# Two of four token tiles sent densely through all 16384 experts, their gate matrix built on chip from one-hots that VectorE makes

## The chip, the cores and the metric

One core of a Trainium2 chip. The metric is the device time of one execution in microseconds (us), the median of several runs; the time before is 3477.59 us (3 runs, 3471.19 to 3479.91). PE is TensorE (the matmul engine; PEld its weight loads), DVE VectorE, ACT ScalarE, POOL GpSimd, SP SyncE. All data are float32.

## The reference

A two-layer encoder trunk on 512 tokens of width 1024 (four tiles of 128 tokens). Each layer mixes tokens with four groups of attention heads, and then adds an expert stage. Of that stage this matters:

```python
def peer_ffn(h, w_q, sub_keys, u_tab, v_tab):
    qry = (hf @ w_q).reshape(t, 8, 2, 128)
    sc = einsum('thcd,hcnd->thcn', qry, sub_keys)        # 8 heads x 2 lists of 128 keys
    s1, i1 = top_k(sc[:, :, 0], 16); s2, i2 = top_k(sc[:, :, 1], 16)
    cand = s1[..., :, None] + s2[..., None, :]           # 256 sums a head
    best, sel = top_k(cand, 16)                          # 16 experts of 16384 a head
    eidx = i1 * 128 + i2 at sel;  gate = softmax(best)
    a = gelu(einsum('chkd,cd->chk', u_tab[eidx], x))     # 128 experts a token
    out = einsum('chk,chkd->cd', gate * a, v_tab[eidx])
```

Each of the 512 tokens uses 128 rows of the tables U and V, whose rows have 1024 elements each. One layer's U and V have 64 MiB (67 MB) each.

## The kernel before, in words

The program writes out the instructions of each engine in order; engines wait for each other with semaphores alone. What sets the order are the lists by which each engine puts its side work between rows of the expert stage (`before_row` and `after_row`, lines 1352, 679 and 891), and the list of PSUM jobs (line 127).

**The start of a layer.** SP loads w_in, masks, gains and latent weights (lines 374 to 384); VectorE waits for all of those at line 1053 and goes on at 1054. PE multiplies by w_in (line 494), then the attention heads follow, w_out (628), and the first tile's queries (646, turned at 655). w_in's first chunk for the next layer is loaded in the middle of the expert stage (line 412), since its place in WB is free by then. The rotary table ROPE is loaded once (line 368).

**The expert stage** (lines 735 to 751 for PE, 935 to 953 for ACT, 1408 to 1424 for VectorE, 446 to 457 for POOL) goes in 512 *rows*. Row (t, s) takes, for each of the 128 tokens of tile t, its s-th expert:

1. POOL gathers 128 rows of the joint table [U, V], 8 KB for each partition, by an indirect DMA into a ring of 6 buffers, from row 128 on 8 (line 454). It waits until the buffer's last row has been worked off.
2. VectorE multiplies U's half by the token and sums it (line 1418): the *row product*.
3. ACT makes gelu (939), times the gate (945), and spreads the weight over a diagonal (951).
4. PE multiplies V's half by this diagonal, two matmuls of 512 columns, summed in PSUM over the tile (746). For 24 rows a layer (every third of 24 to 95) VectorE adds the row to X itself (1349).

A float32 matmul shows in the trace as two passes, each a LDWEIGHTS and a MATMUL of the same shape.

**Routing** (`route_steps`, line 1229) is VectorE's alone: 21 steps that find, in 16 lists of 128 scores, the 16 largest (1242 to 1259), their sums (1262), the 16 largest of 256 sums (1269 to 1277), the positions (1281 to 1285), and the keys behind them by comparison with a 16-long iota (1288 to 1296), then the experts' numbers (1299, 1307) and the best sums less the first (1308); `gates` (1317) makes the softmax. For tile 0 it is done in two parts (heads 0 and 1, then the rest) around the first rows; the steps of tile 1 stand one before each of rows 94 to 114, those of tiles 2 and 3 before every fourth row of the tile ahead. Queries of tiles 1 to 3 (line 665, 16 of 8 matmuls with 384 columns) are made by PE in quarters behind rows 22 to 85, and their w_q chunks come by SP (line 409). Key scores are made at 636.

At a tile's end VectorE adds PSUM to X (1338, 1339); at the layer's end a memset (1424) opens the next layer.

Of the kernel before, what the change touches and what calls it, by code (L numbers as in the profile page):

```python
# [25 lines left out]
P = 128  # L26
# [21 lines left out]
ROWS = NT * SLOTS  # L48
R, R_FIRST = 8, 6
# [4 lines left out]
ROUTES = NT + 1  # L54
EARLY = QB // 2


def ring_plan():

    order, place, before, last = list(range(R_FIRST)), [], [], {}  # L60
    for n in range(ROWS):
        if n == SLOTS:
            order = list(range(R_FIRST, R)) + order
        b = order.pop(0)
        order.append(b)
        place.append(b)
        before.append(last.get(b))
        last[b] = n
    return place, before


def on_dve(n):

    return 24 <= n < 96 and n % 3 == 0
# [4 lines left out]
DVE_LAG = 3  # L79
RING_AT, ROW_BEFORE = ring_plan()  # L80
RING_USES = [RING_AT.count(b) for b in range(R)]
RING_USE = [RING_AT[:n + 1].count(RING_AT[n]) for n in range(ROWS)]

# [43 lines left out]
def psum_jobs():  # L127
# [38 lines left out]
    for i in range(HC):  # L166
        jobs.append((("qry", i), "ACT"))
    return jobs
# [31 lines left out]
def trunk(nc, x, w_in, w_out, w_q, w_uq, w_ukv, subk, peer_uv, g_mix, g_ffn, g_group, g_final, g_c, g_qk,  # L200
          sink, rope, rope_m, masks, out):
    with ExitStack() as ctx:
# [11 lines left out]
        QRY = sb("QRY", [P, HC, SEQ])  # L214
        SH = sb("SH", [P, NT * ZW + 3 * NT * SEQ])
# [8 lines left out]
        IOTI = sb("IOTI", [P, TOPK], I32)  # L224
        IOT = sb("IOT", [P, TOPK])
# [13 lines left out]
        QT, KT = QK[:, 0:2, :], QK[:, 2:4, :]  # L239
        hflat = H[:].rearrange("p t d -> p (t d)")  # L240
# [7 lines left out]
        qflat = QRY[:].rearrange("p a s -> p (a s)")  # L248
# [20 lines left out]
        SPARE = shared(2 * D)  # L269
        DIAG = shared(NDIAG * P).rearrange("p (n m) -> p n m", n=NDIAG)  # L270
# [3 lines left out]
        work = [shared(HC * PK), shared(HC * PK)]  # L274
        REST = work[0].rearrange("p (a n) -> p a n", a=HC)
        SUMS = work[1].rearrange("p (h n) -> p h n", h=PH)
        ONE = [w.rearrange("p (h k a) -> p h k a", h=PH, k=TOPK) for w in work]
# [5 lines left out]
        EIDX = shared(SLOTS)  # L283
        IDX = [shared(SLOTS).bitcast(I32) for _ in range(2)]
        GE = shared(SLOTS).rearrange("p (h k) -> p h k", h=PH)
# [4 lines left out]
        assert place[0] <= NT * ZW + 3 * NT * SEQ  # L290

# [8 lines left out]
        RING += [SPARE, QK[:].rearrange("p a s -> p (a s)"), scr[:, 0:2 * D], scr[:, 2 * D:4 * D]]  # L300
        OUT = BK[:, 7, :].rearrange("p (t n) -> p t n", t=NT)
        SC = BK[:, 0:4, :].rearrange("p b (a n) -> p (b a) n", n=PK)
        YV = [BK[:, 6:8, :], BK[:, 4:6, :]]


        ld_x, ld_const = [sem(f"ld_x{t}") for t in range(NT)], sem("ld_const")
        ld_ga, ld_attn, ld_wo, ld_sub = sem("ld_ga"), sem("ld_attn"), sem("ld_wo"), sem("ld_sub")
# [16 lines left out]
        row_used, row_added, v_taken = sem("row_used"), sem("row_added"), sem("v_taken")  # L324
# [26 lines left out]

        block = ctx.enter_context(nc.Block())
# [3 lines left out]
        def _(sp):  # L356
# [10 lines left out]
            for i in range(4):  # L367
                sp.dma_start(ROPE[:, i], rope[i].rearrange("(t p) n -> p t n", p=P)).then_inc(ld_const, 16)
            for i in range(2):
                sp.dma_start(ROPM[:, i], rope_m[i].rearrange("(t p) n -> p t n", p=P)).then_inc(ld_const, 16)  # L370
            for l in range(DEPTH):

                sp.wait_ge(layer_open, l + 1)
                for c in (1, 2):
                    sp.dma_start(WB[:, WZ_AT[c]:WZ_AT[c] + KD * ZC], w_in[l, c]).then_inc(ld_wz[c], 16)
# [26 lines left out]
                sp.wait_ge(h_ready, (l + 1) * 2 * NT)  # L402
                gain = g_mix[l + 1:l + 2] if l + 1 < DEPTH else g_final
                sp.dma_start(GA[:], gain.broadcast_to([P, D])).then_inc(ld_ga, 16)

                for i in range(HC - QB):
                    full(sp, l, ("qry", i))
                    s = WQ_FROM + i % QB
                    sp.dma_start(WB[:, s * D:(s + 1) * D], w_q[l, i]).then_inc(ld_wq[i], 16)
                if l + 1 < DEPTH:  # L410
                    full(sp, l, ("qry", HC - 1))
                    sp.dma_start(WB[:, WZ_AT[0]:WZ_AT[0] + KD * ZC], w_in[l + 1, 0]).then_inc(ld_wz[0], 16)
# [7 lines left out]
        def _(pool):  # L420
# [4 lines left out]
            nc.gpsimd.iota(IOTI[:], [[1, TOPK]], base=0, channel_multiplier=0).then_inc(iota_done, 1)  # L425
            pool.wait_ge(ld_const, 16 * 6)

            for l in range(DEPTH):
                for g in (0, 2):
# [16 lines left out]
                for n in range(ROWS):  # L446
                    t, s = n // SLOTS, n % SLOTS
                    if s == 0:
                        pool.wait_ge(idx_ready, l * ROUTES + (t + 2 if t else 1))
                    if n == EARLY * TOPK:  # L450
                        pool.wait_ge(idx_ready, l * ROUTES + 2)
                    if ROW_BEFORE[n] is not None:
# [3 lines left out]
                        in_offset=bass.IndirectOffsetOnAxis(ap=IDX[t % 2][:, s:s + 1], axis=0))\  # L456
                        .then_inc(slot[RING_AT[n]], 16)


        @block.tensor  # L460
        def _(pe):
            pe.wait_ge(ident_done, 1)
            for l in range(DEPTH):
# [206 lines left out]
                def next_scores(t, part):  # L670

                    if part == 0:
                        pe.wait_ge(sc_used, l * ROUTES + t + 1)
                        if t == 1:
                            freed(pe, l, ("qry", HC - 2))
                            freed(pe, l, ("qry", HC - 1))
                    key_scores(range(4 * part, 4 * part + 4), QRY[:, :, t * P:(t + 1) * P], part == 3)

                def after_row(t, s):

                    if t == 0:
                        if s == 2:
                            norm_turned("hT2", 1, NT + 2)
                        elif 3 <= s < 11:
                            out_part(6 + (s - 3) // 4, 2 * ((s - 3) % 4), 2 * ((s - 3) % 4) + 2)
                        elif s == 12:
                            norm_turned("hT2", 2, NT + 3)
                        elif s == 20:
                            norm_turned("hT2", 3, NT + 4)
                        elif 22 <= s < 86:  # L690
                            if s == 22:
                                freed(pe, l, ("hT2", 2 * NT - 2))
                                freed(pe, l, ("hT2", 2 * NT - 1))
                            queries_part((s - 22) // 4, (s - 22) % 4)
                        elif 88 <= s < 92:
                            next_scores(1, s - 88)
                    elif t + 1 < NT and 2 <= s < 6:
                        next_scores(t + 1, s - 2)
# [36 lines left out]
                for t in range(NT):  # L735
                    pe.wait_ge(v_taken, l * NT + max(0, t - 1))
                    if t == 1:
                        freed(pe, l, ("qry", HC - 2))
                        freed(pe, l, ("qry", HC - 1))
                    for s in range(SLOTS):  # L740
                        n = t * SLOTS + s
# [12 lines left out]
        def _(act):  # L754
# [13 lines left out]
            for l in range(DEPTH):  # L768
# [122 lines left out]
                def after_row(t, s):  # L891

                    if t == 0:
# [23 lines left out]
                        elif s == 116:  # L917
                            exponents(2)
                    elif t + 1 < NT and s == 96:
                        exponents(t + 2)  # L920
# [574 lines left out]
```

## Time and profile before

| | |
|---|---|
| median of 3 runs | 3477.59 us (3471.19 to 3479.91) |
| the profiled execution | 3473.44 us, span 3471.6, mean granted clock 0.969 |
| busy: PE, PEld | 2843.3 us (82%), 1267.0 (36%) |
| DVE, ACT, POOL | 2041.5 us (59%), 1216.9 (35%), 1160.0 (33%) |
| DMA | 1146 MB, mean 330 GB/s; 1074 MB of them gathers |

Busy time of an engine is the time in which at least one of its instructions ran; two that overlap count once, so busy over count can be less than the mean length. The slices of the span show a stretch of attention and an expert stage for each of the two layers. The clock is that of PE, in tenths of full speed; DMA is the share of time in which the 16 DMA engines had packets under way.

### The profile page before, as it was taken

Reading aid. Unit: us, or ns where it says so; the run is one execution under the profiler, and the core shown is the slowest. Engines: PE = TensorE matmul, PEld = TensorE weight load, DVE = VectorE, ACT = ScalarE, POOL = GpSimd, SP = SyncE. Lnnn points to the kernel's source line nnn. Section 1 sums busy time; section 2 is a strip of 40 time slices with the busy share of each in tenths; the row PEclk is TensorE's granted clock in tenths of the full one; section 3 lists DMA queues with packets and bytes.
Section 4 is the critical chain, followed back from the end, with each engine's and each line's share of the span. In section 5 each row is a group of like instructions: output and inputs, shape, how many; then the busy total and the mean of one; then the engine's idle time right before and its main releaser. Section 6 shows DMA issues by size and latency. Waiting matters only on the chain.

```text
span 3471.6 us, 27972 instructions
## 1 busy us (share of the span) xinstructions
PE 2843.3 (82%) x7720; PEld 1267.0 (36%) x7720; DVE 2041.5 (59%) x4494; ACT 1216.9 (35%) x3704; POOL 1160.0 (33%) x1047
## 2 busy tenths in 40 slices
PE   7899988778778877777798998896777777777776
PEld 3476444323223322222245764442332233222222
DVE  1463775777755865444414647668686567655444
ACT  1254343233333333333312533332333433333333
POOL 1100244344543453333311003443444434433332
PEclk9999999899999999999999999997999999999999
DMA  4210599889999999999922116998999999999997
GB/s 171 79 49 31 201 404 419 341 343 421 421 421 421 420 421 421 421 421 421 382 110 79 49 37 256 413 415 310 378 421 421 421 421 419 421 422 421 421 421 314
DMA packets 166280, 1145.98 MB, mean 330 GB/s; under 512 B 21360, under 2 KB 21872, under 8 KB 33520
## 3 DMA queue, kind: packets, MB, share of 16 engines
q0 software_dynamic: 147456, 1073.81, 75.4%
q1 hardware_dynamic: 18672, 70.40, 5.3%
q8 instruction: 65, 1.06, 0.1%
q14 instruction: 87, 0.71, 0.1%
HBM read 1142.03 MB, written 2.10 MB: 330 GB/s over the span
## 4 chain that ended last, share of the span: by engine, by line
DMA 46%; PE 31%; DVE 14%; ACT 4%; issue 2%; DVEq 1%; SPq 1%; POOL 1%; ACTq 0%; POOLq 0%
DMA WB<-in_peer_uv_dram,SH 23%; DMA HT<-in_peer_uv_dram,SH 15%; PE BK L746 12%; PE BK L494 5%; DMA QK<-in_peer_uv_dram,SH 5%; DVE WB L1418 3%; PE BK L590 3%; DMA SH<-in_peer_uv_dram,SH 3%; PE BK L569 3%; PE BK L628 2%; PE BK L646 2%; ACT SH L951 1%; DVE HT L1418 1%; PE BK L577 1%; ACT SH L945 1%
## 5 line engine op out<-in xcount | busy, mean ns | idle before, releaser
L746 PE MATMUL BK<-WB,SH 128*128 128x512 f32 x2032 | 1026.8, 637 | 317.0 <-ACT SH L951 316.1
L454 POOL DMA_INDIRECT WB<-in_peer_uv_dram,SH x556 | 599.2, 1078 | 1448.5 <-PE BK L746 773.9
L1418 DVE CUSTOM_DVE_ANT_0 WB<-WB,H 128x1024 f32<-128x1024 f32 x556 | 676.3, 1222 | 453.1 <-DMA WB<-in_peer_uv_dram,SH 453.0
L939 ACT ACTIVATE SH<-SH 128x1 f32<-128x1 f32 x1024 | 207.5, 203 | 1607.5 <-DVE SH L1418 1606.9
L746 PEld LDWEIGHTS BK<-WB,SH 128*128 128x128 f32 x2032 | 370.3, 197 | 941.9 <-ACT SH L951 638.0
L746 PE MATMUL BK<-HT,SH 128*128 128x512 f32 x768 | 376.3, 614 | 83.0 <-ACT SH L951 80.2
L951 ACT ACTIVATE SH<-ID,SH 128x128 f32<-128x128 f32 x976 | 391.7, 401 | 31.9
L1418 DVE CUSTOM_DVE_ANT_0 HT<-HT,H 128x1024 f32<-128x1024 f32 x192 | 235.3, 1226 | 223.6 <-DMA HT<-in_peer_uv_dram,SH 223.6
L746 PE MATMUL BK<-SH 128*128 128x512 f32 x552 | 276.8, 625 | 81.3 <-ACT SH L951 81.3
L945 ACT ACTIVATE SH<-SH 128x1 f32<-128x1 f32 x1024 | 301.5, 294 | 33.9
L746 PE MATMUL BK<-QK,SH 128*128 128x512 f32 x552 | 272.5, 617 | 49.8 <-ACT SH L951 49.5
L454 POOL DMA_INDIRECT HT<-in_peer_uv_dram,SH x192 | 209.2, 1090 | 254.8 <-PE BK L746 242.3
L1418 DVE CUSTOM_DVE_ANT_0 QK<-QK,H 128x1024 f32<-128x1024 f32 x138 | 168.9, 1224 | 153.6 <-DMA QK<-in_peer_uv_dram,SH 153.6
L1418 DVE CUSTOM_DVE_ANT_0 SH<-SH,H 128x1024 f32<-128x1024 f32 x138 | 168.9, 1224 | 150.4 <-DMA SH<-in_peer_uv_dram,SH 150.4
L746 PEld LDWEIGHTS BK<-HT,SH 128*128 128x128 f32 x768 | 132.2, 189 | 324.6 <-ACT SH L951 214.3
L494 PE MATMUL BK<-WB,HT 128*128 128x488 f32 x512 | 214.1, 580 | 12.3 <-DVE SH L974 12.3
L454 POOL DMA_INDIRECT SH<-in_peer_uv_dram,SH x138 | 154.5, 1120 | 158.6 <-PE BK L746 151.3
L454 POOL DMA_INDIRECT QK<-in_peer_uv_dram,SH x138 | 148.4, 1075 | 163.9 <-PE BK L746 144.0
L746 PEld LDWEIGHTS BK<-SH 128*128 128x128 f32 x552 | 97.4, 192 | 245.6 <-ACT SH L951 167.3
L665 PE MATMUL BK<-HT,WB 128*128 128x384 f32 x512 | 179.2, 486 | 0.0
L746 PEld LDWEIGHTS BK<-QK,SH 128*128 128x128 f32 x552 | 98.3, 192 | 208.2 <-ACT SH L951 127.5
L974 DVE COPY SH<-BK 128x512 f32<-128x512 f32 (+3 forms) x92 | 59.3, 647 | 172.0 <-PE BK L494 157.9
(152 smaller groups left out, 2499.1 us busy)
## 6 DMA issues: line engine op xcount, KB each, us to landing
WB<-in_w_q_dram SPq DMA_DIRECT2D x56, 512.0 KB, 7.7
WB<-in_w_in_dram SPq DMA_DIRECT2D x8, 1952.0 KB, 9.5
WB<-in_peer_uv_dram,SH POOLq DMA_INDIRECT x556, 14.7
QRY<-in_w_out_dram SPq DMA_DIRECT2D x2, 4096.0 KB, 12.8
QRY<-in_masks_dram SPq DMA_DIRECT2D x4, 1024.0 KB, 16.6
HT<-in_peer_uv_dram,SH POOLq DMA_INDIRECT x192, 15.3
SH<-in_peer_uv_dram,SH POOLq DMA_INDIRECT x138, 15.3
QK<-in_peer_uv_dram,SH POOLq DMA_INDIRECT x138, 15.3
```

What stands on the lines that cost most here:

```text
L454: nc.gpsimd.indirect_dma_start(out=RING[RING_AT[n]], out_offset=None, in_=table, in_offset=bass.IndirectOffsetOnAxis(ap=IDX[t % 2][:, s:s ...
L494: ins = nc.tensor.matmul(b[:, 0:ZC], HT[:, k, t * P:(t + 1) * P], WZ[c][:, k, :], start=(k == 0), stop=(k == KD - 1))
L569: nc.tensor.matmul(BK[:, t, ks], QT[0:w, i % 2, t * P:(t + 1) * P], keys[:, ks], start=True, stop=True).then_inc(s_full, 1)
L590: ins = nc.tensor.matmul(OUT[:, t, :], PT[:, u % 3, kt * P:(kt + 1) * P], v, start=(kt == key_tiles(u)[0]), stop=(kt == key_tiles(u)[-1]))
L628: ins = nc.tensor.matmul(b, HT[:, k, t * P:(t + 1) * P], WO[:, k, n * 512:(n + 1) * 512], start=(k == 0), stop=(k == KD - 1))
L646: ins = nc.tensor.matmul(b.rearrange("p (a n) -> p a n", a=QB), HT[:, k, 0:P], WQ4[(i + WQ_FROM // 4) % (WQ_SLOTS // 4)][:, :, k, :], star ...
L665: ins = nc.tensor.matmul(b[:, 0:SEQ - P], WQ[WQ_FROM + i % QB][:, k, :], HT[:, k, P:SEQ], start=(k == 0), stop=(k == KD - 1))
L746: ins = nc.tensor.matmul(YV[t % 2][:, b, :], DIAG[:, PE_ROWS[n] % NDIAG, :], RING[RING_AT[n]][:, D + b * 512:D + (b + 1) * 512], start=(s ...
L939: nc.scalar.activation(AGELU[:, s:s + 1], ADOT[:, s:s + 1], ACT.Gelu).then_inc(gelu_done, 1)
L945: nc.scalar.activation(WGT[:, s:s + 1], AGELU[:, s:s + 1], ACT.Copy, scale=GATE[t % 2][:, s:s + 1]).then_inc(w_done, 1)
L951: nc.scalar.activation(DIAG[:, PE_ROWS[n] % NDIAG, :], ID[:], ACT.Copy, scale=WGT[:, s:s + 1]).then_inc(diag_ready, 1)
L1418: v.tensor_tensor_reduce(out=u, in0=u, in1=H[:, t, :], scale=1.0, scalar=0.0, op0=ALU.mult, op1=ALU.add, accum_out=ADOT[:, s:s + 1])\
```

## The change

Tiles 0 and 1 (GT = 2) stay gathered, 256 rows a layer in a ring of 6 buffers. Tiles 2 and 3 (DT = 2, 256 tokens) go *densely*:

- **A gate matrix G**, 16384 experts by 256 tokens, is made in two passes of 64 first keys. For each token a one-hot matrix of its 128 selections against 128 second keys (OH2) is multiplied with one against 64 first keys that carries the gate (OH1): one matmul of 64 columns gives the token's 128 x 64 gates. Four tokens are a group: VectorE makes 4 + 4 matrices, PE 4 matmuls, and ACT copies two groups out of PSUM. 64 groups a pass, with 8 rows among them. Both kinds are VectorE's work (`on_pool` is False).
- **Pairs of chunks.** A chunk is 128 experts. For each pair of chunks PE multiplies U's, transposed in a new input table peer_ut, by the 256 tokens (16 matmuls of 256 columns), ACT makes gelu, VectorE multiplies by G (512 columns), and PE multiplies with V's chunk and sums in PSUM (8 matmuls of 512 columns). 32 pairs a pass, 64 a layer. SP loads each chunk of U and V, 512 KB each, four buffers of each kind. With each pair 2 or 3 rows are worked off.
- **Rows.** 74 rows come before the first pass, with the queries in half parts behind rows 22 to 53, the whole routing of tile 2 in front of rows 56 to 62 and of tile 3 in front of 63 to 69 (three steps a row), the first five steps of tile 1 in front of 70 and 71; the rest of tile 1's routing, in two halves of 4 heads, stands two steps a pair in the first 16 pairs. VectorE adds rows 24 to 54 (every second) and all from 82 on, so the other 66 are PE's.
- G lies over QRY and the shared region up to the routing's buffers; the one-hots and the weights WT share places in HT; the selections of the dense tiles are turned by PE and copied by ACT.
- ROPE is loaded in each layer, ahead of w_in's chunks 1 and 2; GA's next gain and w_in's first chunk for the next layer are loaded at the end of the pairs.

```diff
-ROWS = NT * SLOTS
-R, R_FIRST = 8, 6
+GT, DT = 2, 2
+ROWS = GT * SLOTS
+R = 6
+PASSES = 2
+OH_TOK = 4
+FIRST_ROWS = 74
+OH_PER_ROW = 8
...
 def on_dve(n):
 
-    return 24 <= n < 96 and n % 3 == 0
+    return 24 <= n < 56 and n % 2 == 0 or n >= ON_PE
...
+def on_pool(j):
+
+    return False
...
+        def onehots_free(eng, l, p, j):
+
+            if j >= 2:
+                onehots_used(eng, l, p, j - 2)
+            elif p == 0:
+                freed(eng, l, ("selT", DT - 1))
+            else:
+                chunk_used(eng, l, p * PASS_CHUNKS - 1)
+
+        def second_keys(eng, j):
+
+            for m in range(OH_TOK):
+                k = OH_TOK * j + m
+                ins = eng.tensor_scalar(OH2[j % 2][:, m // 2, m % 2, :], IOT[:], I2T[:, k:k + 1], None, ALU.is_equal)
+            return ins
...
+                for q in range(PAIRS):
+                    if q + 3 < PAIRS:
+                        full(sp, l, ("aT", q + 1))
+                        ut_chunks(q + 3)
+                    if q + 2 < PAIRS:
+                        for c in (2 * q, 2 * q + 1):
+                            chunk_used(sp, l, c)
+                            v_chunk(c + UNITS_OF)
...
+                def gates_placed(p, j):
...
+                    for m in range(OH_TOK):
+                        at = (j % 2 * OH_TOK + m) * PASS_CHUNKS
+                        ins = nc.tensor.matmul(b[:, at:at + PASS_CHUNKS], OH2[j % 2][:, m // 2, m % 2, :], OH1[j % 2][:, m, :],
+                                               start=True, stop=True)
+                    ins.then_inc(psum_full if j % 2 else oh_used, 1)
...
+                        for k in range(KD):
+                            ins = nc.tensor.matmul(b[:, n * DTOK:(n + 1) * DTOK], UB[c % UNITS_OF][:, k * P:(k + 1) * P],
+                                                   HT[:, k, SEQ - DTOK:SEQ], start=(k == 0), stop=(k == KD - 1))
...
+                        for t in range(DT):
+                            for b in range(2):
+                                ins = nc.tensor.matmul(YD[t][:, b, :], WT[q % 3][:, n, t * P:(t + 1) * P],
+                                                       VB[c % UNITS_OF][:, b * 512:(b + 1) * 512],
+                                                       start=(c == 0), stop=(c == CHUNKS - 1))
...
+                for p in range(PASSES):
+                    for j in range(PASS_OH):
+                        gates_placed(p, j)
+                        n = rows_by(p, j)
+                        if j % OH_PER_ROW == OH_PER_ROW - 1 and not on_dve(n):
+                            add_row(n)
+                    if p == 0:
+                        pe.wait_ge(sc_used, (l + 1) * SCORES)
+                    first = p * PASS_PAIRS
+                    dense_dots(first)
+                    for q in range(first, first + PASS_PAIRS):
+                        if q + 1 < first + PASS_PAIRS:
+                            dense_dots(q + 1)
+                        dense_sums(q)
...
+                def onehots(p, j):
+
+                    onehots_free(dve, l, p, j)
+                    if not on_pool(j):
+                        second_keys(v, j)
+                    keys = IOT[:, p * PASS_CHUNKS:(p + 1) * PASS_CHUNKS]
+                    for m in range(OH_TOK):
+                        k = OH_TOK * j + m
+                        ins = v.tensor_scalar(OH1[j % 2][:, m, :], keys, I1T[:, k:k + 1], GTT[:, k:k + 1],
+                                              ALU.is_equal, ALU.mult)
+                    ins.then_inc(oh_dve, 1)
+
+                def dense_weights(q):
+
+                    freed(dve, l, ("aT", q))
+                    j = 2 * q % PASS_CHUNKS
+                    v.tensor_tensor(WT[q % 3], WT[q % 3], G[:, j:j + 2, :], ALU.mult).then_inc(wt_ready, 1)
...
+                for n in range(FIRST_ROWS):
+                    before_row(n)
+                    row(n)
+                for p in range(PASSES):
+                    for j in range(PASS_OH):
+                        onehots(p, j)
+                        if j % OH_PER_ROW == OH_PER_ROW - 1:
+                            row(rows_by(p, j))
+                    first = p * PASS_PAIRS
+                    freed(dve, l, ("G", (p + 1) * PASS_JOBS - 1))
+                    dense_weights(first)
+                    for q in range(first, first + PASS_PAIRS):
+                        run(last_steps[2 * q:2 * q + 2])
...
+                        for n in range(*rows_of(q)):
+                            row(n)
+                        if q + 1 < first + PASS_PAIRS:
+                            dense_weights(q + 1)
```

## Rows read from the trace of the kernel before

**Rows 1.** The page: the span in 40 slices (DMA share in tenths, GB/s).

```profile
DMA  4210599889999999999922116998999999999997
GB/s 171 79 49 31 201 404 419 341 343 421 421 421 421 420 421 421 421 421 421 382 110 79 49 37 256 413 415 310 378 421 421 421 421 419 421 422 421 421 421 314
```

**Rows 2.** The page: chain that ended last, shares of the span by engine.

```profile
DMA 46%; PE 31%; DVE 14%; ACT 4%; issue 2%; DVEq 1%; SPq 1%; POOL 1%; ACTq 0%; POOLq 0%
```

**Rows 3.** Windows: us, then PE, PEld, DVE, ACT, POOL busy (x), PEclk, DMA share, GB/s.

```profile
370.00:463.00 93.00, 78.84 (x212) 36.51 (x211) 76.52 (x225) 37.09 (x95) 26.69 (x24) 0.94 0.75 283
463.00:547.00 84.00, 77.90 (x209) 38.73 (x208) 49.81 (x74) 28.73 (x90) 35.45 (x30) 1.00 1.01 418
665.60:742.00 76.40, 45.36 (x77) 15.48 (x78) 74.16 (x233) 17.98 (x60) 25.46 (x19) 0.87 0.76 285
774.00:1735.00 961.00, 763.93 (x1598) 279.86 (x1599) 577.28 (x1193) 350.05 (x1156) 399.38 (x378) 0.98 1.01 418
```

**Rows 4.** Timeline, layers' first products and ends, start of layer 1: start us, us, engine.

```profile
369.99 1.23 DVE L1418 CUSTOM_DVE_ANT_0 WB<-WB,H 128x1024 f32<-128x1024 f32 x1 [5.25 <-DMA WB<-in_peer_uv_dram,SH]
...
1740.30 0.06 DVE L1424 MEMSET NSK<- 128x4 f32 x1
...
1748.37 6.90 PE L494 MATMUL BK<-WB,HT 128*128 128x488 f32 x16
...
1763.74 0.17 DVE L1054 TENSOR_SCALAR NSK<-SK 128x4 f32<-128x4 f32 x1 [10.95 <-DMA QRY<-in_w_ukv_dram]
...
2090.79 1.23 DVE L1418 CUSTOM_DVE_ANT_0 WB<-WB,H 128x1024 f32<-128x1024 f32 x1 [5.42 <-DMA WB<-in_peer_uv_dram,SH]
...
3457.63 0.06 DVE L1424 MEMSET NSK<- 128x4 f32 x1
```

**Rows 5.** Timeline of PE: streams of matmul passes (xcount) and what follows each.

```profile
355.77 4.45 PE L646 MATMUL BK<-WB,HT 128*128 128x512 f32 x10
360.06 0.60 PE L655 MATMUL BK<-ID,H 128*128 128x128 f32 x4
360.50 0.59 PE L646 MATMUL BK<-WB,HT 128*128 128x512 f32 x1
...
502.50 1.45 PE L665 MATMUL BK<-HT,WB 128*128 128x384 f32 x4
503.79 1.88 PE L746 MATMUL BK<-WB,SH 128*128 128x512 f32 x4
```

**Rows 6.** Timeline of VectorE: a stream of 16, constant scalar, pointer scalar, row products.

```profile
662.40 3.27 DVE L1242 MAX8 SH<-BK 128x8 f32<-128x128 f32 x16
...
714.67 0.23 DVE L1281 TENSOR_SCALAR SH<-SH 128x128 uint32<-128x128 uint32 x1
714.82 0.22 DVE L1282 TENSOR_SCALAR SH<-SH 128x128 uint32<-128x128 uint32 x1
...
740.49 0.29 DVE L1307 TENSOR_SCALAR SH<-SH,LOFF 128x128 int32<-128x128 f32 x1
740.69 0.28 DVE L1308 TENSOR_TENSOR SH<-SH 128x128 f32<-128x128 f32 x1
740.89 1.22 DVE L1418 CUSTOM_DVE_ANT_0 WB<-WB,H 128x1024 f32<-128x1024 f32 x1
...
742.04 1.22 DVE L1418 CUSTOM_DVE_ANT_0 WB<-WB,H 128x1024 f32<-128x1024 f32 x1
```

**Rows 7.** Groups by line and shape: busy us, mean ns, idle before.

```profile
L1349 DVE SCALAR_TENSOR_TENSOR X<-WB,SH,X 128x1024 f32<-128x1024 f32 x48 | 61.7, 1285 | 4.5
...
L1246 DVE FIND_INDEX8 SH<-SH,BK 128x8 uint32<-128x128 f32 x128 | 34.2, 289 | 0.0
...
L1307 DVE TENSOR_SCALAR SH<-SH,LOFF 128x32 int32<-128x32 f32 x2 | 0.5, 242 | 0.2
```

**Rows 8.** DMA issues, 458 to 600 and page: xcount, KB each, us to landing.

```profile
WB<-in_w_q_dram SPq DMA_DIRECT2D x12, 512.0 KB, 7.8
...
WB<-in_w_in_dram SPq DMA_DIRECT2D x8, 1952.0 KB, 9.5
```

More of the change, by code:

```diff
@@ L82 @@
 RING_USE = [RING_AT[:n + 1].count(RING_AT[n]) for n in range(ROWS)]
+POOL_OH = [sum(on_pool(k) for k in range(j + 1)) for j in range(PASS_OH)]
 HEADS = [(g, h) for g in (0, 2, 1, 3) for h in range(NH)]
@@ L373, in _ @@
                 sp.wait_ge(layer_open, l + 1)
+                for i in range(4):
+                    sp.dma_start(ROPE[:, i], rope[i].rearrange("(t p) n -> p t n", p=P)).then_inc(ld_rope, 16)
                 for c in (1, 2):
@@ L668, in queries_part @@
                         ins.then_inc(psum_full, 1)
[L670 to L698, printed above, removed]
@@ L1341, in _, with outputs, split @@
-                first, rest = route_steps(0, 0, EARLY), route_steps(0, EARLY, PH)
-                later = [None] + [route_steps(t) for t in range(1, NT)]
+                def outputs(t, ys):
+                    for b in range(2):
+                        xs = X[:, t, b * 512:(b + 1) * 512]
+                        v.tensor_tensor(xs, xs, ys[:, b, :], ALU.add)
+                def split(steps):
+                    return steps[0] + steps[1]
+                gate = [g.rearrange("p (h k) -> p h k", h=PH) for g in GATE]
@@ new lines, in _ @@
+                early = split(route_steps(0, 0, EARLY, REST, SUMS[:, 0:EARLY], [o[:, 0:EARLY] for o in ONE]))
+                late = split(route_steps(0, EARLY, PH, REST, SUMS[:, EARLY:PH], [o[:, EARLY:PH] for o in ONE]))
+                dense = [split(route_steps(GT + i)) for i in range(DT)]
+                half = PH // 2
+                room = ROOM_1.rearrange("p (h n) -> p h n", h=half)
+                room_one = ROOM_1.rearrange("p (h k a) -> p h k a", h=half, k=TOPK)
+                second = route_steps(1, 0, PH, REST_1)[0]
@@ new lines, in _, with run, dot @@
+                halves = [route_steps(1, i * half, (i + 1) * half, REST_1, room, [room_one, room_one])[1]
+                          for i in range(2)]
+                last_steps = halves[0] + halves[1]
+                def run(steps):
+                    for step in steps:
+                        dve.drain()
+                        step()
+                def dot(n):
+                    t, s = n // SLOTS, n % SLOTS
+                    landed(dve, l, n)
+                    u = RING[RING_AT[n]][:, 0:D]
+                    v.tensor_tensor_reduce(out=u, in0=u, in1=H[:, t, :], scale=1.0, scalar=0.0,
+                                           op0=ALU.mult, op1=ALU.add, accum_out=ADOT[:, s:s + 1])\
+                        .then_inc(dot_done, 1)
@@ L1408, in _ @@
                 scores_here(0)
[L1409 removed]
+                for step in early:
                     step()
                     dve.drain()
[L1412 to L1420 removed]
+                for n in range(FIRST_ROWS):
+                    before_row(n)
+                    row(n)
```

565 lines of the change are left out of this document (359 added, 206 removed).

## The prediction, made before the changed kernel was run

> **What bounds the kernel now.** I read the slices first. The DMA row has two long plateaus of 9 and above at about 421 GB/s, one for each layer, and little between them [rows 1]: these are the expert stages, in which each of 512 rows of gathers brings 128 x 8 KB, 1.05 MB, so 2.49 us a row. The chain agrees, with DMA at 46% ahead of PE at 31% [rows 2]. The windows show where this holds. Behind row 128 it holds for 961 us of a layer: DMA share 1.01, PE busy for 764 us and VectorE for 577, so both have room [rows 3]. It does not hold at the start of the stage: in the 93 us from the first row, and while VectorE works through a tile's routing (74.2 of 76.4 us busy), the DMA share falls to 0.75 and 0.76 [rows 3]. So bytes set the long part, and VectorE's selection of experts sets a short one. From a layer's first row product to its closing memset, this stage takes 1740.3 - 370.0 = 1370.3 us in layer 0 and 3457.6 - 2090.8 = 1366.8 in layer 1 [rows 4], 2737.1 in all. All that the change touches, but for some loads at a layer's start, lies in these two stretches.
>
> **What the change removes.** 256 of 512 gathers a layer go, and 634 us of pure transfer with them; the two dense tiles' rows lose their products, gates and diagonals. What remains and what comes in is 256 x 1.05 + 2 x 67 MB (U and V whole, once) = 403 MB, 957 us at 421 GB/s. If bytes still set the time, the stage would come down to about that. I find that they don't: three stretches follow each other that barely share time, because G lies over QRY and the shared region, the one-hots lie over the weights' place in HT, and so each waits for the last reader of the one before.
>
> **First 74 rows.** Up to the start of the queries nothing changes: 93 us [rows 3]. *Queries:* now two parts follow each row, on PE. A pass of a float32 matmul (each is two passes) starts every 0.429 us with 512 columns ((360.06 - 355.77)/10), 0.322 with 384 (1.29/4), 0.110 with 128 (0.44/4) [rows 5]. 16 queries x 16 passes x 0.322 = 82.4, and the 16 rows of these 32 that stay on PE have 4 passes each: 27.5. Sum 110 us, PE-bound: the gathers and twelve weight loads need 32 x 2.49 + 15 = 95. The row products and the sixteen sums on VectorE take about 32 x 1.3 + 16 x 1.3 = 62, hidden under PE; without this cover they'd still be under the DMA. *Scores* of tile 2: a copy and 32 passes x 0.110, 4 us, for which VectorE waits. *Routing of the dense tiles*, formerly spread over the gathers: the window 665.6 to 742.0 holds 20 of a tile's 21 steps, 21 row products (1.15 us from start to start) and one row sum [rows 3, 6]. 76.4 - 24.2 - 1.4 = 50.8, plus the first step, 16 maxima in 3.3 us, minus the expert numbers that a dense tile needs no more, 0.7: 53 us. Each tile now stands within 7 rows (8 us), so 61 each, 122 us for both; the 14 gathers under them take 35, so VectorE is bare. *Tile 1's lists*, five of these steps, each 16 times an instruction: two maxima at 0.20 [rows 6], three finds or replacements at 0.27 (34.2/128 [rows 7]), 19; with four products 5, two gates 1.4: 26. *Turning the second selection* for PE, ScalarE and back: 4.5, an estimate from a row's chain of about 2.7 us and six passes and three copies. Sum 93 + 110 + 4 + 122 + 26 + 4.5 = 359.5, say 360 us.
>
> **The one-hots, 128 groups a layer.** Each group is four comparisons of 128 columns with one pointer scalar and four of 64 with two. No row has this form. The nearest, L1307 (128 columns, float32 in, pointer scalar), lets the next instruction start 0.20 us later and lasts 0.29 [rows 6]; with 32 columns it lasts 0.24 [rows 7], so columns count for little. With a constant scalar the next starts after 0.15 [rows 6]. Bounds for a group: 8 x 0.15 = 1.20 us below; whole durations, 4 x 0.29 + 4 x 0.26 = 2.2, above, and 2.4 if the second pointer costs as much as the first (0.06). I take 4 x 0.20 + 4 x 0.20, and 0.12 for the second pointer and the wait on PE two groups back: 1.72. It is nearest to L1307, whose operand kinds it has. PE needs 4 matmuls, 8 passes at 0.11 or less, 0.87 us; ScalarE one copy in two groups, about 0.6: both hidden. So 128 x 1.72 = 220 us. Within them come 16 rows: eight at 1.32 (product and drain), eight whose sum is VectorE's too, at 1.15 + 0.17 + 1.20 = 2.5 (a row sum lasts 1.285 [rows 7], a little of it overlapped): 31. Sum 251 us. DMA stands almost still here, 16 rows in it, which take 40.
>
> The Trainium skill (VectorE: DVE Perf Modes, section The TRN2 errata) prices a VectorE instruction from SBUF at 58 cycles plus the columns over the mode's factor. By it a group would be 4 x 127 + 4 x 94 ns = 0.88 us, and the forecast below would be 3525 instead of 3740. The trace speaks against it: even the constant form takes 0.15 from start to start, not 0.127.
>
> **The pairs, 64 a layer.** Products with U: 2 chunks x 8 matmuls of 256 columns, 32 passes. A 256-column pass has no row; between 0.110 and 0.322 on the line of these rows it is 0.215. 6.88 us. Sums with V: 8 matmuls of 512, 16 x 0.429 = 6.86. A pair is 13.74 us of PE, 64 are 880. Beside it lie the bytes: 2.6 rows and four half-megabyte chunks, 4.82 MB or 11.45 us; VectorE: 2.6 x 2.5 + 0.7 for the weights, 7.2 us, and in the first 16 pairs 33 us of tile 1's selection in all; ScalarE under 5. Each is under 13.74. A chunk is asked for about 20.6 us before its use (U after its predecessor's products, V likewise); under full gathers half a megabyte lands in 7.8 us [rows 8]. GA's load for the next layer and w_in's first chunk now go out at the layer's end: the latter 7 us before the layer opens, landing in 9.5 [rows 8], while its reader starts 8 us behind the opening [rows 4]. Hidden; if not, a few us once. The reloaded ROPE goes ahead of the loads that VectorE awaits at 1763.7 [rows 4]: 2 us, once.
>
> **Sum.** A layer: 360 + 251 + 880, two fillings between passes 3, last sums to memset 3.5 = 1497.5. Two: 2995. Against 2737: +258, with ROPE +260. The profiled execution took 3473.4 (span 3471.6); the median shown, 3477.6, is 4 above, so 3477.6 + 260 = 3738, which I round to 3740. In this sum PE and VectorE take turns: VectorE sets the routing and the one-hots, PE the queries and the pairs, and little of one lies under the other.
>
> **Rivals.**
> *A dearer group:* whole durations and second pointers, 2.2 to 2.4 us. 0.48 to 0.68 x 256 groups = +123 to +174: 3863 to 3914. For it: no row has two pointers. A granted clock of 1.2 GHz would give the same: it was down to 0.87 in a stretch where PE was busy for 59% [rows 3], and here it is for half; PE's 1.7 us would then come level with VectorE. Chance 0.12, with its lower part within my range.
> *A cheaper group*, priced as the constant form: 1.20, -133 us: 3607; or cheaper still, until PE's 0.87 sets it, -218: 3522. Still slower than before. Against it: the pointer form's 0.20. Chance 0.08. The Trainium skill (VectorE: DVE Perf Modes, The TRN2 errata) would put it at that cheap end.
> *Transfers bind the pairs.* If the gathers hold the chunks back and four of them land two by two, 15.6 us a pair: +1.9 x 128 = +238, 3980. It decides once a chunk lands later than 20.6 us or two need over 10.3 each. Against it: 7.8 at share 1.0, and here the rings aren't full. Chance 0.05.
> *Not slower: the 256-column passes.* Place: the products with U. If such a pass costs what one of 128 does, 0.110, PE's pair is 10.4 and the bytes set 11.45: -2.29 x 128 = -293, 3447. No change needs a pair of 11.7, a pass of 0.151. Against it: 384 and 512 columns follow the line through 128 within 1%. Chance 0.04.
> *The change isn't what it says:* the diff has 256 rows, 128 chunks, and no one-hot on POOL. I give that nothing.
>
> **How the numbers follow.** My case has 0.71, and the likeliest time, 3740. Its own range: a group at 1.6 to 1.95, the start 8 us less or 15 more a layer, 2 us of clock at each pass's start: 3690 to 3830. The range reaches down to 3650, into the cheaper group, and up to 3865, to the dearer one's lower end. 0.3% (10 us) is about what a measurement of this kernel can tell from no change. Faster by more: 0.03, from the last mechanism; same 0.02, the edge where it is partly so and groups are cheap; slower 0.95.
>
> **What would show it.** VectorE's one-hots at 1.7 us a group with PE half idle and DMA near 0.2; two plateaus a layer with PE without gaps, 440 us each, DMA share near 0.85; the first 74 rows at 360 us, with VectorE full in their last 150. I'd be wrong if PE waits on U or V, if VectorE waits on PE within a group, or if a pass of 256 columns isn't 0.215 us.

## The result, and the profile after

The changed kernel takes 3848.5 us (median of 4 runs, 3845.5 to 3850.3) against 3477.9 (4 runs): ratio 1.107, 95% interval 1.105 to 1.109, so it is 371 us slower. Forecast were 3740 and 262 slower.

The page of the profiled execution (span 3848.5): slices of clock, DMA share and GB/s, and the chain by engine.

```profile
PEclk9999996658999958999998999966599999589999
DMA  4112793315999916999821128933179998179996
GB/s 154 72 45 99 287 373 134 134 55 216 342 359 351 337 55 229 348 356 350 294 105 72 45 111 326 365 109 126 44 258 353 350 349 302 59 266 347 353 348 252
...
PE 78%; DVE 16%; DVEq 1%; ACT 1%; DMA 1%; issue 1%; SPq 1%; ACTq 0%
```

The two plateaus of [rows 1] are four now, at about 350 GB/s. In the gaps ahead of the four, where the routing and the one-hots are, the DMA share falls to 0.1 to 0.4, and the clock row falls to 5 and 6. The chain has turned round: PE has 78% of it, DMA 1%, where DMA had 46% [rows 2].

The windows of layer 0, cut near where the work changes: up to the queries, the queries with tile 2's scores and its first routing steps, the rest of the routing of the dense tiles, the first one-hots, the first pairs, the second one-hots, the second pairs. Columns as in [rows 3].

```profile
371.50:464.00 92.50, 78.82 (x212) 36.58 (x211) 76.38 (x225) 37.00 (x95) 30.91 (x24) 0.94 0.75 287
464.00:591.00 127.00, 116.05 (x358) 64.96 (x356) 70.46 (x162) 29.71 (x99) 39.06 (x34) 0.97 0.95 363
591.00:734.50 143.50, 65.82 (x142) 29.03 (x142) 133.47 (x503) 23.02 (x66) 20.27 (x18) 0.67 0.37 126
734.50:896.60 162.10, 139.71 (x544) 117.48 (x545) 119.43 (x528) 25.15 (x57) 6.81 (x8) 0.54 0.17 61
896.60:1337.30 440.70, 440.70 (x1536) 291.94 (x1535) 258.26 (x380) 60.61 (x204) 117.46 (x83) 1.00 0.93 342
1338.00:1477.70 139.70, 116.19 (x512) 110.98 (x513) 128.97 (x536) 20.95 (x45) 6.56 (x7) 0.51 0.20 69
1477.70:1920.00 442.30, 442.30 (x1538) 292.96 (x1537) 223.97 (x283) 55.94 (x201) 113.48 (x79) 1.00 0.91 335
```

And the start of the routing and the end of the layer, on the timeline:

```profile
579.03 0.15 DVE L1191 COPY TICK<-LOFF 128x1 f32<-128x1 f32 x1 [8.27 <-PE BK L755]
...
1920.40 2.48 DVE L1570 TENSOR_TENSOR X<-X,BK 128x512 f32<-128x512 f32 x4 [1.87 <-PE BK L837]
...
1923.41 0.06 DVE L1718 MEMSET NSK<- 128x4 f32 x1 [0.46 <-issue]
```

What is to be seen:

- **First 74 rows**, 363 us (forecast 360). VectorE's wait for tile 2's scores ends at 579.03, so 12 us of the routing lie in the second line: the queries and scores take 115.0 us (forecast 110 and 4), the routing with tile 1's lists and the turning 155.5 (152.5). In the third line VectorE is busy for 133 of 143.5 us and the DMA share is 0.37: little lies beside its routing.
- **One-hots**, 162.1 + 139.7 = 301.8 us (forecast 251). VectorE is busy for only 74% of the first, PE for 86%, and PEclk is 0.54 and 0.51, near the lower of the clock's two levels.
- **Pairs**, 440.7 and 442.3 (forecast 440 each): PE is busy for the whole of both lines, 440.70 of 440.70 and 442.30 of 442.30 us, at clock 1.00. The DMA share is 0.93 and 0.91, where the forecast had it near 0.85; VectorE is busy for 59% and 51%.
- From the first row product (371.5) to the closing memset (1923.4) the stage takes 1551.9 us, against 1370.3 before [rows 4]. Layer 1 is the same to 0.1 us.

PE in the middle of the pairs:

```profile
1000.34 7.07 PE L825 MATMUL BK<-HT,WB 128*128 128x256 f32 x32
1007.25 3.60 PE L837 MATMUL BK<-WB,HT 128*128 128x512 f32 x8
1010.68 3.60 PE L837 MATMUL BK<-GG,HT 128*128 128x512 f32 x8
1014.11 7.07 PE L825 MATMUL BK<-HT,H 128*128 128x256 f32 x32
```

Two U chunks take 32 passes in 1007.25 - 1000.34 = 6.91 us, 0.216 a pass; then 16 of 512 columns take 6.86. A pair is 13.77 us, 13.74 forecast. PE goes straight from one group of matmuls into the next.

The three groups of instructions that make G (x count, busy us, mean ns):

```profile
L814 PE MATMUL BK<-HT 128*128 128x64 f32 x2048 | 455.8, 413 | 68.5 <-DVE HT L1622 67.0
...
L430 DVE TENSOR_SCALAR HT<-IOT,HT 128x128 f32<-128x128 f32 x1024 | 223.1, 281 | 112.1 <-PE BK L814 92.6 <-ACT GC L1075 12.6 <-PE BK L837 6.5
...
L1622 DVE TENSOR_SCALAR HT<-IOT,HT,GC 128x64 f32<-128x64 f32 x1024 | 249.6, 310 | 0.0
```

A comparison of 128 columns with one pointer scalar has a mean length of 281 ns; in a stream of them the next one starts after 197. Of 64 columns with two pointers it is 310, and 223 from start to start. A group is 4 x 0.197 + 4 x 0.223 = 1.68 us of VectorE, where the forecast had 1.72 with its allowance for waiting. So VectorE's price was right, and still the one-hots took 51 us more a layer. The Trainium skill (VectorE: DVE Perf Modes, The TRN2 errata) would price the two at 0.127 and 0.094 us; the trace's 0.197 and 0.223 decide.

### The profile page after: what moved, and what is told of

It is laid out like the page before. It is cut to its first block, busy times and chain, and to the rows that moved or that the text cites. A ratio compares the mean times of both kernels' runs of the same rounds, so it can differ in the third digit from the quotient of the medians.

```text
span 3848.5 us, 36606 instructions
## 1 busy us (share of the span) xinstructions
PE 3465.5 (90%) x12548; PEld 2299.3 (60%) x12548; DVE 2338.5 (61%) x6000; ACT 753.3 (20%) x2110; POOL 725.3 (19%) x535
## 4 chain that ended last, share of the span: by engine, by line
PE 78%; DVE 16%; DVEq 1%; ACT 1%; DMA 1%; issue 1%; SPq 1%; ACTq 0%
PE BK L825 23%; PE BK L837 23%; PE BK L814 6%; PE BK L613 5%; PE BK L847 5%; PE BK L784 4%; DVE HT L1622 3%; PE BK L747 3%; DVE HT L430 3%; PE BK L709 3%; PE BK L688 3%; PE BK L765 1%; PE BK L696 1%; DVEq L1589 1%; DVE BIG L1468 1%
## 5 line engine op out<-in xcount | busy, mean ns | idle before, releaser
L560 POOL DMA_INDIRECT WB<-in_peer_uv_dram,BIG x344 | 452.1, 1314 | 2032.7 <-DVE X L1605 1010.3
L1605 DVE SCALAR_TENSOR_TENSOR X<-WB,BIG,X 128x1024 f32<-128x1024 f32 x254 | 326.2, 1284 | 354.8 <-ACT BIG L1099 337.6
L814 PE MATMUL BK<-HT 128*128 128x64 f32 x2048 | 455.8, 413 | 68.5 <-DVE HT L1622 67.0
L814 PEld LDWEIGHTS BK<-HT 128*128 128x128 f32 x2048 | 437.6, 321 | 104.0 <-issue 87.4
L837 PE MATMUL BK<-WB,HT 128*128 128x512 f32 x1024 | 459.7, 592 | 0.0
L825 PE MATMUL BK<-HT,WB 128*128 128x256 f32 x2048 | 456.7, 381 | 0.0
L1596 DVE CUSTOM_DVE_ANT_0 WB<-WB,H 128x1024 f32<-128x1024 f32 x344 | 418.6, 1218 | 60.2 <-DMA WB<-in_peer_uv_dram,BIG 60.1
L825 PE MATMUL BK<-HT,H 128*128 128x256 f32 x2048 | 452.5, 379 | 0.0
L825 PEld LDWEIGHTS BK<-HT,WB 128*128 128x128 f32 x2048 | 392.4, 192 | 81.5 <-issue 30.8
L825 PEld LDWEIGHTS BK<-HT,H 128*128 128x128 f32 x2048 | 389.1, 190 | 78.5 <-issue 28.7
L430 DVE TENSOR_SCALAR HT<-IOT,HT 128x128 f32<-128x128 f32 x1024 | 223.1, 281 | 112.1 <-PE BK L814 92.6
L1622 DVE TENSOR_SCALAR HT<-IOT,HT,GC 128x64 f32<-128x64 f32 x1024 | 249.6, 310 | 0.0
```

Source lines behind the costliest of these rows:

```text
L430: ins = eng.tensor_scalar(OH2[j % 2][:, m // 2, m % 2, :], IOT[:], I2T[:, k:k + 1], None, ALU.is_equal)
L560: nc.gpsimd.indirect_dma_start(out=RING[RING_AT[n]], out_offset=None, in_=table, in_offset=bass.IndirectOffsetOnAxis(ap=IDX[t][:, s:s + 1] ...
L814: ins = nc.tensor.matmul(b[:, at:at + PASS_CHUNKS], OH2[j % 2][:, m // 2, m % 2, :], OH1[j % 2][:, m, :], start=True, stop=True)
L825: ins = nc.tensor.matmul(b[:, n * DTOK:(n + 1) * DTOK], UB[c % UNITS_OF][:, k * P:(k + 1) * P], HT[:, k, SEQ - DTOK:SEQ], start=(k == 0), ...
L837: ins = nc.tensor.matmul(YD[t][:, b, :], WT[q % 3][:, n, t * P:(t + 1) * P], VB[c % UNITS_OF][:, b * 512:(b + 1) * 512], start=(c == 0), s ...
L1596: v.tensor_tensor_reduce(out=u, in0=u, in1=H[:, t, :], scale=1.0, scalar=0.0, op0=ALU.mult, op1=ALU.add, accum_out=ADOT[:, s:s + 1])\
```

## The experiments

Two theories stood against each other for these 51 us. C, for clock: PE is granted 1.2 GHz there, a 64-column pass with its weight load then takes 0.213 us instead of the forecast's 0.11 or less, and PE, which was to be hidden, becomes the bound. V: VectorE's instructions and their waits set it. Below, "first" and "second stretch" are the times from the first OH1 comparison of a pass to its first product with U, in layer 0: 161.3 and 139.0 us in the changed kernel. All times are medians of 4 runs; the kernel before, run beside them, lay between 3471.1 and 3481.1. Windows have the columns of [rows 3].

**e1_rows_dve.** The rows inside the first pass get their sum from VectorE.

```diff
-ON_PE = FIRST_ROWS + PASS_ROWS
+ON_PE = FIRST_ROWS
```

> The eight rows inside the first pass of one-hots get their sum from VectorE instead of PE, as in the second pass. Theory C (clock): during the one-hots PE runs at 1.2 GHz, eight passes of 0.213 us are 1.71 us a group, level with VectorE's 1.68, and a row on PE, 4 x 0.43 us at full clock, costs double and holds the groups behind it; then the first pass falls from 162 to the second one's 140 us, -22 a layer: about 3805. Theory V (VectorE's instructions alone set the stretch): eight more sums of 1.2 us a layer: about 3868.

3806.8, 42 us less. The first stretch fell from 161.3 to 137.7, the second stayed at 138.7: VectorE has more to do, and the time falls. VectorE's waits for PE at L430 in the stretch fall from 36.5 to 10.0 us. Where the 24 us had been shows in the timeline of the changed kernel, around one row:

```profile
749.37 1.21 DVE L1596 CUSTOM_DVE_ANT_0 WB<-WB,H 128x1024 f32<-128x1024 f32 x1
...
752.57 0.40 ACT L1105 ACTIVATE BIG<-ID,BIG 128x128 f32<-128x128 f32 x1
...
753.02 0.50 PEld L847 LDWEIGHTS BK<-WB,BIG 128*128 128x128 f32 x2 [1.73 <-ACT BIG L1105]
...
756.59 2.32 PE L814 MATMUL BK<-HT 128*128 128x64 f32 x16
...
758.06 0.88 DVE L430 TENSOR_SCALAR HT<-IOT,HT 128x128 f32<-128x128 f32 x4 [4.11 <-PE BK L814]
```

The row product (749.37) leads to the diagonal at 752.57 and PE's four passes from 753.02 to 756.59, 3.57 us where four such passes take 1.72 at full clock (0.429 each [rows 5]). PE's groups stand behind them in the program, both one-hot buffers are full, and VectorE waits for 4.11 us.

**e2_one_row.** One row in each pass instead of eight; the pairs take the others.

```diff
-OH_PER_ROW = 8
+OH_PER_ROW = 64
```

> One row inside each pass of one-hots instead of eight; the 14 others of a layer go to the pairs (2.8 a pair, 12.0 us of bytes against 13.74 of PE). Theory C: 64 groups at about 1.75 us and one row, 115 us a pass instead of 162 and 140, -72 a layer: about 3705, with the clock at half in both passes and the pairs as before (441 us). Theory V: the rows give back their own VectorE time only, 7 x 1.3 + 7 x 2.5 = 27 a layer: about 3795.

3756.2, -92: between the two forecasts. The stretches are 130.0 and 124.6, the pairs unchanged (441.0, 442.5) with 14 rows more a layer in them. The rows had hidden the bare group: it takes 1.94 us, not 1.75. Its loop, two groups of it:

```profile
802.10 0.88 DVE L430 TENSOR_SCALAR HT<-IOT,HT 128x128 f32<-128x128 f32 x4
...
802.30 3.65 PE L814 MATMUL BK<-HT 128*128 128x64 f32 x16 [0.25 <-DVE HT L1622]
802.88 0.98 DVE L1622 TENSOR_SCALAR HT<-IOT,HT,GC 128x64 f32<-128x64 f32 x4
804.28 0.87 DVE L430 TENSOR_SCALAR HT<-IOT,HT 128x128 f32<-128x128 f32 x4 [0.42 <-PE BK L814]
805.07 0.97 DVE L1622 TENSOR_SCALAR HT<-IOT,HT,GC 128x64 f32<-128x64 f32 x4
...
805.99 0.88 DVE L430 TENSOR_SCALAR HT<-IOT,HT 128x128 f32<-128x128 f32 x4
...
806.19 3.22 PE L814 MATMUL BK<-HT 128*128 128x64 f32 x14 [0.24 <-DVE HT L1622]
```

It repeats every 806.19 - 802.30 = 3.89 us. 16 passes make 16 x 0.213 = 3.42 of them. The remaining 0.47 is handing over: after two groups PE finds no finished one-hots and waits (0.25 and 0.24 us, for L1622), because VectorE could begin on that buffer only when PE had wholly finished with it: it had itself waited 0.42 us for PE at 804.28. So neither engine alone sets the group. Each buffer is written (from 804.28, 1.76 us with the gap to the end of its last matrix), then read (8 x 0.213 = 1.71), then written again: with 0.42 for the two handovers this makes the 3.89 us in which both buffers are used once. No run made the ring deeper; that its two buffers join the prices in this way is read from the waits, and e5_tt below agrees.

**e3_pool.** POOL makes the second-key one-hots of every fourth group.

```diff
-    return False
+    return j % 4 == 3
```

> POOL makes the second-key one-hots of every fourth group. Theory V: VectorE's mean group falls by 0.2 us, -50 in all: about 3798. Theory C: PE's 1.71 us a group stays the bound, no gain: 3838 to 3855, and more if POOL's four comparisons take longer than a group and are waited for.

3893.6, slower by 45. POOL needs 4.0 us here for four comparisons that take VectorE 0.8 (at its median, 0.64 us for one, it would be 2.6), and PE waits for it:

```profile
1400.41 4.04 POOL L430 TENSOR_SCALAR HT<-IOT,HT 128x128 f32<-128x128 f32 x4 [6.01 <-PE BK L814]
...
1404.59 3.65 PE L814 MATMUL BK<-HT 128*128 128x64 f32 x16 [2.52 <-POOL HT L430]
```

The run doesn't tell C from V: the wait for a slow POOL was expected under C alone, but it would have come about by either. It does say that keeping POOL out of it, as the changed kernel does, is right.

**e4_warm.** Two of a group's four gate matmuls twice over, 12 narrow passes.

```diff
-                    for m in range(OH_TOK):
+                    for m in (0, 1) + tuple(range(OH_TOK)):
```

> PE makes two of a group's four gate matmuls twice over (same place, same result), 12 passes a group instead of 8. Theory C: the busier PE is granted 2.4 GHz, 12 passes are then 1.3 us, VectorE's 1.68 sets the group, and the first pass's rows cost PE half: 130 us a pass, -42 a layer, about 3765. If the clock stays at 1.2 GHz, 12 x 0.213 = 2.56 us a group: about +200, 4050. Theory V: 3849 within 10.

3967.7, +119, between the two forecasts of C and nothing like V's. The stretches are 189.3 and 172.9. In the second:

```profile
1370.00:1530.00 160.00, 152.81 (x711) 151.69 (x710) 120.10 (x495) 20.37 (x44) 6.55 (x7) 0.50 0.14 49
```

PE is busy for 153 of 160 us, and the clock stays at 0.50, its lower level of 1.2 GHz. VectorE has the same work and is busy for 75%, so the added time is PE's. The rise from 1.71 to 2.56 us a group would be +218 over 256 groups, but with its rows a group of the second stretch had already taken 139.0 / 64 = 2.17, and takes 172.9 / 64 = 2.70 here. That being busy would bring the clock back was wrong. The Trainium skill (TensorE: Matmul & The Clock Gate, Part 1) has recent activity of the engine set the clock; here time busy alone did not do it.

**e5_tt.** The four second-key comparisons in one tensor_tensor over 512 columns.

```diff
-            for m in range(OH_TOK):
-                k = OH_TOK * j + m
-                ins = eng.tensor_scalar(OH2[j % 2][:, m // 2, m % 2, :], IOT[:], I2T[:, k:k + 1], None, ALU.is_equal)
-            return ins
+            full4 = [P, 2, 2, P]
+            k = OH_TOK * j
+            return eng.tensor_tensor(OH2[j % 2], IOT[:].unsqueeze(1).unsqueeze(1).broadcast_to(full4),
+                                     I2T[:, k:k + OH_TOK].rearrange("p (a t) -> p a t", a=2).unsqueeze(3)
+                                     .broadcast_to(full4), ALU.is_equal)
```

> The four second-key comparisons of a group in one tensor_tensor of 512 columns (0.60 us instead of 0.79): VectorE's group shrinks by 0.19 us, 1.68 to 1.49. Theory C (PE at 1.2 GHz sets the group with 8 x 0.213 us): no gain, 3840 to 3852. Theory V (VectorE sets it): -0.19 x 256 = -49, about 3800.

3819.9, -29: neither theory's number. The stretches are 153.7 and 132.8. Two groups away from the rows, each line the end of a wait for PE on the same buffer:

```profile
1352.48 0.69 DVE L430 TENSOR_TENSOR HT<-IOT,HT 128x512 f32<-128x512 f32 x1 [0.42 <-PE BK L815]
...
1356.19 0.69 DVE L430 TENSOR_TENSOR HT<-IOT,HT 128x512 f32<-128x512 f32 x1 [0.41 <-PE BK L815]
```

The loop is 3.71 us, 0.18 less than the 3.89 of e2_one_row: VectorE's saving counts once in two groups, as it must if the loop is one group of VectorE and one of PE, one behind the other. Over 128 loops that is 23 of the 29 us.

**e6_half_gates.** As e2_one_row, with the gate matmuls of every second token left out.

```diff
-                    for m in range(OH_TOK):
+                    for m in range(0, OH_TOK, 2):
```

> One row in each pass, as in e2_one_row (3756), and only two of a group's four gate matmuls (the gates of every second dense token are left out): 4 passes a group. VectorE's work is the same. Theory C: PE needs 0.85 us at 1.2 GHz, VectorE's 1.68 to 1.75 sets the group instead of 1.94: -0.2 to -0.26 x 256, 3690 to 3705. Theory V: 3756.

3690.1, -66 against e2_one_row, with stretches of 112.8 and 107.5. VectorE does all that it did: so PE's time had been part of the loop. With half of it, 1.76 + 0.85 + 0.42 = 3.03 us for two groups is below the 2 x 1.68 = 3.36 that VectorE needs, and VectorE alone sets the pace. 107.5 us with one row in them are 64 groups at 1.64 to 1.68, VectorE's own rate.

**e7_fill.** As e2_one_row, with more work for PE in the first pass: two matmuls of 256 columns for each two groups.

```diff
+                    if p == 0 and j % 2 == 0:
+                        for _ in range(2):
+                            nc.tensor.matmul(BK[:, 0, 0:256], ID[:], ROPM[:].rearrange('p a t n -> p (a t n)'), start=True, stop=True)
```

> One row in each pass (3756), and in the first pass PE makes two more matmuls of 256 columns for each two groups, into a bank that nobody reads then: 4 wide passes beside 16 narrow ones. They are there to see whether wider passes get PE its 2.4 GHz: if so, PE needs 2.6 us for two groups, VectorE's 3.4 sets them, and the first pass falls from 128 to 112, about 3724. If the clock stays at 1.2 GHz, two groups take 5.1 us and more, about +41 in each first pass, 3838. Theory V: 3756 either way, since VectorE has no more to do.

3723.4, where 3724 was forecast for a clock that rises. The windows of the first and the second stretch in this one kernel:

```profile
740.00:846.00 106.00, 89.59 (x629) 82.57 (x628) 103.86 (x492) 18.75 (x33) 0.00 (x0) 0.99 0.02 6
1296.00:1412.00 116.00, 109.92 (x480) 104.76 (x480) 103.84 (x478) 17.56 (x30) 0.00 (x0) 0.50 0.01 3
```

The first stretch has more passes (x629 against x480), PE at 0.99 of its clock, and VectorE busy for 98%. The second, without the wide passes, is at 0.50. The first stretch fell from 130.0 to 114.2 us though work was added to it.

**e9_fill_both and e10_fill_tt.** The same in both passes (bank 6 in the second, free by then), and with e5's comparison too.

```diff
+                    if j % 2 == 0:
+                        for _ in range(2):
+                            nc.tensor.matmul(BK[:, 6 * p, 0:256], ID[:], ROPM[:].rearrange('p a t n -> p (a t n)'),
+                                             start=True, stop=True)
```

> e7_fill with the idle wide matmuls in the second pass too (into a bank that is free then). Theory C: the second pass runs at 2.4 GHz as well and falls from 124.6 to about 108 us, -33 in all from 3723: about 3691. Theory V: 3723.

> The same, and the four second-key comparisons in one tensor_tensor. With PE at full clock VectorE's 1.68 us set the group, so now its 0.19 us count whole: -49, about 3642. If PE still binds, half of it or less, as e5_tt gave -29: 3662 or more. Either way slower than the kernel before, whose 3477 would need another 165 us from the routing or the pairs.

3690.3 and 3647.5. In e9 both stretches run at 0.99, with VectorE busy for 98 and 99%:

```profile
739.00:845.00 106.00, 89.45 (x629) 82.53 (x627) 103.74 (x492) 18.84 (x34) 0.00 (x0) 0.99 0.02 7
1295.00:1396.00 101.00, 85.73 (x602) 79.16 (x601) 99.68 (x477) 17.56 (x30) 0.00 (x0) 0.99 0.01 3
```

They take 114.3 and 109.1 us, and with the shorter comparison 103.4 and 98.2: -43 where e5 alone had given -29, for now VectorE is the bound. This is the fastest version found, ratio 1.050 (1.049 to 1.052) to the kernel before. It isn't faster than that.

**e8_half_k.** The products with U sum over 512 of the 1024 inputs.

```diff
-                        for k in range(KD):
+                        for k in range(KD // 2):
...
-                                                   HT[:, k, SEQ - DTOK:SEQ], start=(k == 0), stop=(k == KD - 1))
+                                                   HT[:, k, SEQ - DTOK:SEQ], start=(k == 0), stop=(k == KD // 2 - 1))
```

> The products with U sum over half of the 1024 inputs (4 of 8 matmuls a chunk left out; all bytes still move): PE's pair falls from 13.74 to 10.3 us. If PE alone sets the pairs, -3.44 x 128 = -440: 3408. If the bytes' 11.45 us a pair then bind at 421 GB/s, -293: 3555. If PE doesn't set them now: 3849.

3565.1, against 3555 forecast for the bytes. A pass of pairs takes 369.4 to 372.9 us, 11.6 a pair, where PE has 10.3 of work:

```profile
895.00:1265.00 370.00, 339.84 (x1018) 191.56 (x1017) 258.00 (x380) 61.16 (x204) 118.54 (x83) 0.99 1.00 404
```

DMA share 1.00 at 404 GB/s. So PE did set the pairs, and the bytes lie about 2.2 us a pair below it: cheaper passes would gain no more than that.

**e12_short_routing.** Five of a dense tile's 20 routing steps left out.

```diff
+                    if t >= GT:
+                        picked = [all_sums] + 5 * [lambda: None] + [places, places_float]
```

> The changed kernel with 5 of the 20 routing steps of each dense tile left out (the two searches of the 16 best of 256 sums; the dense tokens then use what lies in the buffers): 40 instructions a tile, about 15.4 us of VectorE. If VectorE alone sets the stretch in front of the one-hots, as the forecast had it, all of it comes back: -31 a layer, 3787. If gathers or PE set it, as they did for much of this work before: 3835 to 3849.

3784.6, -64 where 4 x 15.4 = 62 us of VectorE's work are gone: what VectorE does there stands bare in the time.

**e11_rope_once.** ROPE is loaded in layer 0 alone, so layer 1's rotary uses other data.

```diff
-                for i in range(4):
+                for i in range(4 if l == 0 else 0):
...
-                dve.wait_ge(ld_rope, (l + 1) * 64)
+                dve.wait_ge(ld_rope, 64)
```

> The changed kernel without the reload of ROPE in layer 1, whose rotary then uses what tile 1's selection left there. My term for it was 2 us; the trace shows 8.7 us more between the opening of layer 1 and its first row product. If the reload makes all of that, 3840; if it is the later load of w_in's first chunk that delays the masks, 3846 to 3849.

3843.2, -5.3, but its ratio to its own runs of before is 1.107 as well: by the runs alone nothing can be said. The traces settle more. From layer 1's opening to its first row product it is 350.5 us before, 359.2 with the change and 352.0 here. So the reload makes 7 of the 9 us. The end of the wait in the changed kernel:

```profile
1950.50 0.17 DVE L1277 TENSOR_SCALAR NSK<-SK 128x4 f32<-128x4 f32 x1 [14.61 <-DMA BIG<-in_w_ukv_dram]
...
1951.30 1.18 PE L613 MATMUL BK<-WB,HT 128*128 128x488 f32 x1 [4.68 <-DVE BIG L1196]
```

VectorE waits up to 1950.50, 27.1 us behind the opening, where it was 23.4 [rows 4], and PE stands still for 4.7 us (0.9 before). That is under 4 of the 7 us; what makes the rest stays open.

## Why it came out so

By the forecast's own steps, a layer (in us):

| term | forecast | measured | what showed it |
|---|---|---|---|
| first 74 rows | 359.5 | 363 | windows; e12_short_routing |
| one-hots | 251 | 301.8 | e1, e2, e4, e6, e7, e9 |
| pairs | 880 | 883 | PE timeline; e8_half_k |
| filling and end | 6.5 | about 4 | timeline |
| start of layer 1 (once) | 2 | 8.7 | e11_rope_once |

The direction and the reason hold: for most of the stage PE and VectorE take turns, and the bytes no longer bind. The pass of 256 columns, which no row showed and which carried 440 us of a layer's sum, is 0.216 us for an estimated 0.215. The routing stands bare, as said. The queries were PE's: from 464.0 to 574.5 it is busy for all of the 110.5 us, at 1.00 of its clock. A small slip in the working, 634 us of transfer taken away where 256 x 2.49 gives 637, enters no sum.

**The step that was mis-sized is the one-hots'.** It reads "PE needs 4 matmuls, 8 passes at 0.11 or less, 0.87 us ... hidden". The eight passes take 1.71 us, because PE is granted 1.2 GHz, and this has two effects. With VectorE's 1.68 and only two buffers they make a group of 1.94 instead of 1.72, 28 us a layer; and each of the eight rows that PE works off in the first pass holds up both engines, 24 us a layer by e1_rows_dve. Together that is about the 51 us a layer, 102 in all. The two profiled executions are 3848.5 - 3471.6 = 376.9 us apart, 117 more than the forecast's 260, so this is 102 of 117; between the forecast 3740 and the median it is 109. The forecast did name the clock, but as a rival, and said that PE's 1.7 us "would then come level with VectorE". The two level engines, joined by two buffers, did not run at the longer of their two prices here, but at 0.2 us a group more. One of the forecast's own signs of being wrong, "if VectorE waits on PE within a group", came about: 0.42 us in every second group. It also read the low clock as a sign that PE isn't busy; e4_warm and e7_fill show that this was not it.

The rivals: the cheaper group, which the Trainium skill's figures spoke for, did not come, as VectorE's instructions cost what the nearest row had said. The dearer group came about, for the reason that the forecast had put second under it, the clock: 1.94 us bare, and with the rows' waits (301.8 - 31) / 128 = 2.1, just below the 2.2 to 2.4 given. The second pointer was not the reason: 64 columns with it are 0.026 us dearer than 128 without. So the result lies above the 3690 to 3830 that the forecast gave its own case, in the strip up to 3865 that it had left to this rival. Transfers never bound the pairs. The not-slower case needed a 256-column pass of 0.151 us; it is 0.216.

## What to carry to other kernels

- When work moves from the DMA engines to a sequence of other engines' stretches, add the stretches and not the loads: here VectorE was busy for 61% of the span and the DMA engines moved 228 GB/s on the mean, and still layer 0's stage took 182 us more. Add up the busiest engine too: PE's busy times in the seven windows make 1399.6 us, 256 of them one-hots at half clock, and this is already more than the 1370.3 that the stage took before. So better overlap alone would not have made this change pay.
- Price a matmul pass that the trace doesn't have at both levels of the clock, and where two engines come out level, look at the depth of the ring between them (not varied here). Filling PE's gaps with wide matmuls that nobody reads gained 66 us in all here.
- Keep rows of another kind out of a tightly joined loop, since the groups behind them in PE's program wait: moving 14 rows a layer from the one-hots to the pairs was worth 92 us for one changed constant (e2_one_row).

## What was not expected of the hardware

- PE busy for 153 of 160 us with 64-column passes stayed at 1.2 GHz all the time; with four 256-column passes for each 16 such passes it was at 0.99 of full clock, though busy for only 85% (90 of 106 us). Why the one stays low and the other doesn't isn't settled by these runs.
- Two pointer scalars and a second operation on 64 columns: 0.223 us from start to start; one pointer on 128 columns: 0.197. One such comparison of 128 columns took POOL 0.64 us at the median, and four took 4.04 us in the stretch shown of e3_pool.
- Half-megabyte chunks from SP's queue beside the gathers: DMA share 1.00 at 404 GB/s in e8_half_k, where gathers alone had 1.01 at 418 [rows 3].
